# Hybrid decoder step: the router's last sums of squares by TensorE, the first expert weights split while the token rows form, and the gather's halves awaited one by one

**Profiler page.** How to read it: one execution, slowest core, us unless ns; L and a number is a source line. 1 busy time by engine, 2 the same in 40 slices (tenths; PEclk the granted TensorE clock), 3 DMA queues, 4 the chain that set the end, 5 groups by cost and what they waited for, 6 DMA issues and landing times.

```text
span 1538.7 us, 22985 instructions
## 1 busy us (share of the span) xinstructions
PE 1511.1 (98%) x8481; PEld 1198.3 (78%) x8481; DVE 1228.0 (80%) x1208; ACT 1009.6 (66%) x871; POOL 161.3 (10%) x206
## 2 busy tenths in 40 slices
PE   9999999999989999999999999999999999999997
PEld 7998999999988877776776776776776777777775
DVE  6958766646875668888888888888888888888888
ACT  5645533335545377787777778778778778778776
POOL 3033100002023250000000000000000000000010
PEclk9999999999999999999999999999999999999999
DMA  7466545455442679999999999999999999999993
GB/s 214 139 204 221 165 165 165 158 178 173 143 137 78 220 253 380 377 359 385 369 365 381 371 366 380 374 376 362 378 382 353 382 381 357 380 381 350 392 373 133
DMA packets 234263, 449.97 MB, mean 292 GB/s; under 512 B 16712, under 2 KB 83344, under 8 KB 234208
## 3 DMA queue, kind: packets, MB, share of 16 engines
q1 hardware_dynamic: 226208, 422.98, 76.7%
q0 software_dynamic: 7376, 24.53, 5.5%
q10 hardware_dynamic: 624, 1.70, 0.3%
HBM read 434.62 MB, written 14.57 MB: 292 GB/s over the span
## 4 chain that ended last, share of the span: by engine, by line
PE 94%; DVE 4%; ACT 1%; issue 1%; POOL 0%; DVEq 0%; POOLq 0%; ACTq 0%
PE bank L1075 29%; PE bank L1077 28%; PE bank L1076 28%; PE bank L1704 1%; PE bank L1307 1%; PE bank L1275 0%; DVE work L2209 0%; PE bank L1638 0%; PE bank L1618 0%; PE bank L1733 0%; PE bank L1035 0%; PE bank L1296 0%; DVE ring_lo L2250 0%; DVE ring_lo L2288 0%; PE bank L1534 0%
## 5 line engine op out<-in xcount | busy, mean ns | idle before, releaser
L2863 DVE TENSOR_TENSOR w_lo<-ring,w_hi 128x2048 fp32r<-128x2048 f32 x337 | 771.3, 2291 | 122.1 <-ACT w_hi L2117 120.5
L2117 ACT ACTIVATE w_hi<-ring 128x2048 fp32r<-128x2048 f32 x337 | 645.5, 1918 | 223.0 <-PE bank L1077 223.0
L1075 PE MATMUL bank<-w_hi,xg_hi 128*96 128x512 f32 x896 | 355.9, 397 | 1.0 <-DVE xg_lo L2873 1.0
L1077 PE MATMUL bank<-w_hi,xg_lo 128*96 128x512 f32 x896 | 353.5, 395 | 0.0
L1076 PE MATMUL bank<-w_lo,xg_hi 128*96 128x512 f32 x896 | 351.8, 393 | 0.0
L1077 PE MATMUL bank<-work_split,ring_lo 128*128 128x288 f32 x920 | 271.4, 295 | 0.0
L1075 PE MATMUL bank<-work_split 128*128 128x288 f32 x904 | 268.4, 297 | 2.5 <-DVE ring_lo L2250 1.2
L1076 PE MATMUL bank<-work_split 128*128 128x288 f32 x904 | 265.9, 294 | 0.0
L1077 PEld LDWEIGHTS bank<-w_hi,xg_lo 128*96 128x96 f32 x896 | 144.6, 161 | 63.0
L1075 PEld LDWEIGHTS bank<-w_hi,xg_hi 128*96 128x96 f32 x896 | 144.5, 161 | 61.3 <-DVE w_lo L2863 2.1
L1076 PEld LDWEIGHTS bank<-w_lo,xg_hi 128*96 128x96 f32 x896 | 145.0, 162 | 59.7
(11 more groups left out here) (458 smaller groups left out, 1618.0 us busy)
## 6 DMA issues: line engine op xcount, KB each, us to landing
ring<-in_moe_w_gu_dram SPq DMA_DIRECT2D x225, 1024.0 KB, 6.1
ring<-in_moe_w_down_dram SPq DMA_DIRECT2D x112, 1024.0 KB, 6.1
ring<-in_ffn_w_gu_dram SPq DMA_DIRECT2D x22, 1024.0 KB, 5.1
ring<-in_gla_w_in_dram SPq DMA_DIRECT2D x12, 1024.0 KB, 5.6
ring<-in_mlstm_w_in_dram SPq DMA_DIRECT2D x12, 1024.0 KB, 5.2
ring<-in_ffn_w_down_dram SPq DMA_DIRECT2D x8, 1024.0 KB, 5.1
out_dram<-work POOLq DMA_DIRECT2D x9, 512.0 KB, 4.3
work<-in_state_gla_S_dram POOLq DMA_DIRECT2D x8, 512.0 KB, 7.8
```

Source lines behind the costliest of these rows:

```text
L1075: pe.matmul(out, w_hi_, x_hi, start=first, stop=False, skip_group_check=True)
L1077: return pe.matmul(out, w_lo_, x_hi, start=False, stop=last, skip_group_check=True)
L2117: ac.activation(w_hi[:, j % SPLIT, :], src, ACT.Copy).then_inc(whi_ready, 1)
L2863: ve.tensor_tensor(w_lo[:, j % SPLIT, :], src, w_hi[:, j % SPLIT, :].bitcast(F32), ALU.subtract)\
```

**Old kernel.**

| | us |
|---|---|
| median of 3 runs (lowest, highest) | 1540.68 (1539.18, 1541.15) |
| profiled execution: its own time | 1540.53 |
| profiled execution: span of the trace | 1538.7 |
| TensorE busy | 1511.1 (98%) |
| TensorE weight load busy | 1198.3 (78%) |
| VectorE busy | 1228.0 (80%) |
| ScalarE busy | 1009.6 (66%) |
| GpSimd busy | 161.3 (10%) |

**Task.**

```python
h = rms_norm(x, norm_ffn[i])
probs = jax.nn.softmax((x @ w_router + b_router).astype(F32), axis=-1)   # x is h here
top_p, top_i = lax.top_k(probs, TOP_K)
top_p = top_p / jnp.sum(top_p, axis=-1, keepdims=True)
gates = jnp.sum(jax.nn.one_hot(top_i, N_EXPERTS, dtype=F32) * top_p[..., None], axis=-2)
for e in range(N_EXPERTS):
    y = y + (gates[..., e:e + 1] * swiglu(x, w_gu[e], w_down[e]).astype(F32)).astype(x.dtype)
```

**Patch.** The sums of squares of channel tiles 6 and 7 are no longer taken from token rows. ScalarE squares the tiles of `xT` into `hT` (`last_square`), ahead of each tile's copy, and TensorE multiplies them by a column of ones, 3 products a tile, into three free columns of bank `Mlog`, behind the logits. VectorE adds them in two instructions in place of one, after a wait for `Mlog`. `squares` moves to another part of the work area.

The high part of weight slot 0 moves up on ScalarE, to between the fifth and the sixth turned tile. Its low part is made in two halves on VectorE: one with `token_gain(7)` between the mean and the polish, one behind `chosen`. It was one instruction behind the gate table.

The gather becomes two parts: half 0, the gate columns, half 1. ScalarE writes `xg_hi` in place of VectorE, each half after its own bank, and ahead of the loop. In each turn of the loop TensorE awaits each half of the tokens ahead of the slot that multiplies it (slots 0 and 1), in place of both ahead of slot 0.

```diff
@@ -378,7 +378,7 @@
-        squares = area(6912, TT, D)
+        squares = area(8192, TT, D)
...
@@ -1220,6 +1221,11 @@
                     if kt == 0 and tt < 2:
                         mm.then_inc(split_used, 1)
                 if kt == KT - 1:
+                    for c in (KT - 2, KT - 1):
+                        pe.wait_ge(last_sq_ready, c - KT + 3)
+                        for tt, (t0, n) in enumerate(TS):
+                            mm = pe.matmul(bk[0:n, TT * NE + tt:TT * NE + tt + 1], hT[:, c, t0:t0 + n], ones[:, 0:1],
+                                           start=False, stop=(c == KT - 1), skip_group_check=True)
                     end(mm, "Mlog")
 
 
@@ -1628,24 +1634,19 @@
             for n in range(2):
                 pe.matmul(psum[uses["Mga1"][0]][:, 0:T], ones[:, :], going[:, :], start=True, stop=True)
 
-            def gather(bank_of):
-
-                for half in range(2):
-                    b = bank_of(half)
-                    for m in range(4):
-                        kt = 4 * half + m
-                        for tt in range(TT):
-                            mm = pe.matmul(psum[b][:, m * CAP:(m + 1) * CAP], h_tok[:, tt, kt * P:(kt + 1) * P], sel[:, tt, :],
-                                           start=(tt == 0), stop=(tt == TT - 1))
-                    mm.then_inc(bank_full[b], 1)
-
-            def first_bank(half):
-                begin(f"Mga{half}")
-                return uses[f"Mga{half}"][0]
+            def gather(half):
+
+                bk = begin(f"Mga{half}")
+                for m in range(4):
+                    kt = 4 * half + m
+                    for tt in range(TT):
+                        mm = pe.matmul(bk[:, m * CAP:(m + 1) * CAP], h_tok[:, tt, kt * P:(kt + 1) * P], sel[:, tt, :],
+                                       start=(tt == 0), stop=(tt == TT - 1))
+                end(mm, f"Mga{half}")
 
             pe.wait_ge(h_scaled, TT)
             pe.wait_ge(sel_ready, 1)
-            gather(first_bank)
+            gather(0)
 
             def item_rows(out):
 
@@ -1655,6 +1656,7 @@
 
             pe.wait_ge(gates_ready, 1)
             end(item_rows(begin("Mgt")), "Mgt")
+            gather(1)
             pe.wait_ge(items_ready, 1)
             n_items = pe.value_load(tab_i[0:1, 15:16], min_val=NE, max_val=NE + MORE)
 
@@ -1689,6 +1691,8 @@
                     b = (GB if kind == "g" else UB)[nth % 2]
                     pe.wait_ge(*loop_before(b, nth // 2, i))
                     for x in range(2):
+                        if kind == "g" and nth == 0:
+                            pe.wait_ge(*loop_before(GAB[x], 0, i))
                         hi, lo = parts(kind, nth, x)
                         for m in range(HALF):
                             kt = x * HALF + m
@@ -1733,8 +1737,6 @@
                             mm = pe.transpose(psum[b][:, m * CAP:(m + 1) * CAP], xg_tok[:, kt * P:(kt + 1) * P], ident[0:CAP, 0:CAP])
                         mm.then_inc(bank_full[b], 1)
 
-                for b in GAB:
-                    pe.wait_ge(*loop_before(b, 0, i))
                 project("g", 0)
                 project("u", 0)
                 for nth in range(1, STEPS):
...
@@ -2083,22 +2085,40 @@
             out_bits(1, 2)
 
 
+            def weight_hi(j, i, first=False):
+
+                src, s = expert_slot(j)
+                ac.wait_ge(slot_loaded[s], i * (16 * PER // RING) + 16 * (loads_before(s) + j // RING + 1))
+                if not first:
+                    split_free(ac, j, i)
+                ac.activation(w_hi[:, j % SPLIT, :], src, ACT.Copy).then_inc(whi_ready, 1)
+
             out_bits(1, 3)
             ac.wait_ge(tok_cleared, 2)
+
+            def last_square(kt):
+
+                ac.wait_ge(*copied(f"L1w{kt}"))
+                ac.activation(hT[:, kt, :], xT[:, kt, :], ACT.Square, bias=zero).then_inc(last_sq_ready, 1)
+
             for kt in range(KT):
                 if kt == KT - 3:
                     step(ac.activation(r_tok[:, :], par[:, 0:TT], ACT.Abs_reciprocal_sqrt, bias=zero))
+                    ac.wait_ge(olo_ready, KT * 2)
+                    weight_hi(0, 0, first=True)
+                if kt >= KT - 2:
+                    last_square(kt)
                 bk = take(f"Mx{kt}")
                 cols = slice(kt * P, (kt + 1) * P)
                 ac.activation(x_acc[:, 0:2, cols], bk[:, 0:2 * P].rearrange("p (a b) -> p a b", a=2), ACT.Copy)
                 free(ac.activation(x_acc[0:NSM, 2, cols], bk[0:NSM, 2 * P:3 * P], ACT.Copy), f"Mx{kt}")
-                if kt in (KT - 3, KT - 1):
-                    part, cols = (0, slice(0, (kt + 1) * P)) if kt < KT - 1 else (1, slice((KT - 2) * P, D))
+                if kt == KT - 3:
+                    cols = slice(0, (kt + 1) * P)
                     ac.wait_ge(*copied(f"Mx{kt}"))
                     ac.wait_ge(*copied(f"Mx{kt - 1}"))
                     for tt, (t0, n) in enumerate(TS):
                         ac.activation(squares[0:n, tt, cols], x_acc[0:n, tt, cols], ACT.Square, bias=zero[0:n],
-                                      accum_out=st[0:n, part, tt:tt + 1]).then_inc(rsq_ready, 1)
+                                      accum_out=st[0:n, 0, tt:tt + 1]).then_inc(rsq_ready, 1)
             ac.wait_ge(rmean_ready, 1)
             ac.activation(r_tok[:, :], st[:, 2, :], ACT.Abs_reciprocal_sqrt, bias=zero).then_inc(rinv_ready, 1)
             ac.wait_ge(r_ready, 1)
@@ -2108,16 +2128,10 @@
             ac.wait_ge(logit_ready, 1)
             ac.activation(st[:, 0, :], st[:, 5, :], ACT.Exp, bias=zero).then_inc(prob_ready, 1)
 
-            def weight_hi(j, i, first=False):
-
-                src, s = expert_slot(j)
-                ac.wait_ge(slot_loaded[s], i * (16 * PER // RING) + 16 * (loads_before(s) + j // RING + 1))
-                if not first:
-                    split_free(ac, j, i)
-                ac.activation(w_hi[:, j % SPLIT, :], src, ACT.Copy).then_inc(whi_ready, 1)
-
-            ac.wait_ge(*full("L1w7"))
-            weight_hi(0, 0, first=True)
+            for half in range(2):
+                ac.wait_ge(*full(f"Mga{half}"))
+                ac.activation(xg_hi[:, 4 * half:4 * half + 4, :],
+                              psum[uses[f"Mga{half}"][0]][:, 0:4 * CAP].rearrange("p (k c) -> p k c", k=4), ACT.Copy).then_inc(hi_ready, 1)
             ac.wait_ge(items_ready, 1)
             n_items = ac.value_load(tab_i[0:1, 15:16], min_val=NE, max_val=NE + MORE)
 
...
@@ -2788,6 +2802,15 @@
                 ve.tensor_tensor(h_tok[:, 0:2, cols], x_acc[:, 0:2, cols], g_ffn[:, cols].unsqueeze(1).broadcast_to([P, 2, P]), ALU.mult)
                 ve.tensor_tensor(h_tok[0:NSM, 2, cols], x_acc[0:NSM, 2, cols], g_ffn[0:NSM, cols], ALU.mult).then_inc(hg_ready, 1)
 
+            def weight_lo_half(x):
+
+                src, s = expert_slot(0)
+                cols = slice(x * SLOT // 2, (x + 1) * SLOT // 2)
+                ve.wait_ge(whi_ready, 1)
+                ins_ = ve.tensor_tensor(w_lo[:, 0, cols], src[:, cols], w_hi[:, 0, cols].bitcast(F32), ALU.subtract)
+                if x:
+                    ins_.then_inc(wlo_ready, 1)
+
             residual("L1w", (0, 1))
             out_lo(1, 3)
             ve.wait_ge(tok_cleared, 2)
@@ -2795,15 +2818,20 @@
             for m in range(2, KT):
                 residual("L1w", (m,))
                 for kt in token_after[m]:
-                    token_gain(kt)
-            ve.wait_ge(rsq_ready, 2 * TT)
-            step(ve.tensor_tensor(st[:, 2, :], st[:, 0, :], st[:, 1, :], ALU.add))
+                    if kt < KT - 1:
+                        token_gain(kt)
+            ve.wait_ge(rsq_ready, TT)
+            bk = take("Mlog")
+            step(ve.tensor_tensor(st[:, 2, 0:2], st[:, 0, 0:2], bk[:, TT * NE:TT * NE + 2], ALU.add))
+            step(ve.tensor_tensor(st[0:NSM, 2, 2:3], st[0:NSM, 0, 2:3], bk[0:NSM, TT * NE + 2:TT * NE + 3], ALU.add))
             ve.tensor_scalar(st[:, 2, :], st[:, 2, :], 1.0 / D, EPS, ALU.mult, ALU.add).then_inc(rmean_ready, 1)
+            token_gain(KT - 1)
+            ve.wait_ge(*full("L1w7"))
+            weight_lo_half(0)
             ve.wait_ge(rmean_ready, 1)
             ve.wait_ge(rinv_ready, 1)
             polish(st[:, 2, :], r_tok[:, :], st[:, 4, :], lambda ins_: ins_.then_inc(r_ready, 1))
             ve.wait_ge(r_ready, 1)
-            bk = take("Mlog")
             for tt, (t0, n) in enumerate(TS):
                 ins_ = stt(lg[0:n, tt, :], bk[0:n, tt * NE:(tt + 1) * NE], r_tok[0:n, tt:tt + 1], b_rt[0:n, :], ALU.mult, ALU.add)
             free_step(ins_, "Mlog")
@@ -2826,6 +2854,7 @@
             step(ve.tensor_tensor(oh2[:, :, :], e_no, spread(top_f[:, :, 1:2]), ALU.is_equal))
             ve.tensor_tensor(chosen[:, 0:2, :], oh1[:, 0:2, :], oh2[:, 0:2, :], ALU.add)
             ve.tensor_tensor(chosen[0:NSM, 2, :], oh1[0:NSM, 2, :], oh2[0:NSM, 2, :], ALU.add).then_inc(chosen_ready, 1)
+            weight_lo_half(1)
             bk = take("Mrank")
```

(3 more changed lines are left out.)

**Estimate beforehand.** TensorE was taken to bound the expert loop without slack, so its start sets the end. Slot 1's 3.3 us delay plus 1.2 for the clock made 4.5 us, 1545.2 us forecast, range 1542.3 to 1546.9.

**Effect.** The kernel needs nearly the same time, 0.36% more.

| | before | after |
|---|---|---|
| median of 7 runs each, us (lowest, highest) | 1541.15 (1539.18, 1543.26) | 1546.60 (1544.96, 1550.01) |
| ratio to before, 95% interval | | 1.0036 (1.0026, 1.0046) |
| span of the profiled execution, us | 1538.7 | 1543.1 |

The change makes the kernel slower by 0.36%, some 5.5 us. The forecast was 4.5 us, a time of 1545.2 and a range of 1542.3 to 1546.9. The measured 1546.6 lies near the upper end of that range.

A forecast was written before the change was run, and what follows sets the result against it.

The forecast's parts named there:

- Part 1, squares: Router, ahead of the mean: squares moved from ScalarE to TensorE, worth 0.3 us, between 0.4 and a loss of 0.1.
- the dearer bound: TensorE behind the logits: the squares' 12 records priced at the gather's step of 0.116 us, 1.4 us in all.
- The lower price: TensorE behind the logits: the squares' 12 records at 1.0 us, from six logit records taking 0.51 us.
- The gain of 0.3 us: VectorE's mean, ahead of the root: claimed 0.3 us earlier with the squares on TensorE.
- the sentence that called the ones filler: TensorE ahead of the gather: multiplied ones are filler, the true chain runs behind them from squares to ranks; no size given.
- Part 2, halves: VectorE: slot 0's first low half delays polish through gather 0.9 us (0.7 to 1.3); the second half adds 0 to 0.1.
- Part 3: TensorE's gather in two parts, gate columns (0.59 us) between: half 1 ready at 561.85, loop starts 0.2 us later.
- Part 4, ScalarE's series: Loop head: copy, table load, w_hi, w_lo queue behind Mga1, 6.2 us; slot 1 3.3 us later, TensorE stalls 3.1.
- that rival: ScalarE's loop entry: table load costs twice, another 1.28 us, 5.8 us slower in all, 1546.5; chance 0.07.
- Part 5, clock: TensorE behind the stall at slot 1: clock falls to 0.50 for some 3 us, costing 1.2 us (0 to 1.9).
- the clockless rival: TensorE at slot 1: the same 3.3 us delay but the clock holds, 1544.0; chance 0.22.
- Sum: Whole kernel: 3.3 us to slot 1 plus 1.2 for the clock, 4.5 us later, median 1545.2.

The follow-up runs named there:

- e_squares_only: The kernel before with only the squares of tiles 6 and 7 summed by TensorE, 11 filler products kept; ratio 1.0012 to before.
- c_lo_late: The changed kernel with token_gain(7) back in its old place and slot 0's low-part halves behind the marks and the pick; ratio 1.0048 to before.
- i_after_8: The changed kernel with 8 filler products of ones in place of 11, nothing else; one run, 1543.62 us against 1541.5 for before beside it.
- h_late_8: The changed kernel with nothing ahead of the polish and 8 filler products in place of 11; one run, 1547.51 us against 1541.5 for before.
- b_xg_vector: The changed kernel with xg_hi written by VectorE again, so ScalarE doesn't wait for the gather before the loop; ratio 1.0017 to before.
- f_wait_only: The kernel before with one added wait: ScalarE waits for the gather's second bank before entering the loop; ratio 1.0017 to before.

**Why the prediction was right, and where not.**

- **Part 1, squares.** Twelve records take 1.38 us, the dearer bound, not 1.0. The lower price came from the logits' 0.51 us on the chain. That leaves out their first weight load, which ran under the transposes. TensorE's weight loads of the changed kernel have the same pace for both:

```profile
545.24 0.68 PEld L1219 LDWEIGHTS bank<-w_rt,xT 128*128 128x128 f32 x6
545.94 1.36 PEld L1227 LDWEIGHTS bank<-ones,hT 128*128 128x128 f32 x12
```

From 545.24 to 545.94 it is 0.117 us a record, and 0.115 for the squares by the step of 1.38. The gain of 0.3 us was 0.04 (e_squares_only). The step that failed is the sentence that called the ones filler and left them out of the sum. In the earlier trace rows they end at 552.79; the marks end at 552.73. The two agreed to 0.06 us, so 1.38 us put ahead of the fillers delays the gather by 1.1 (e_squares_only).
- **Part 2, halves.** The polish came 1.1 us later (0.9 forecast), and the second half was hidden. But that this carries the gather with it was only half the truth: it is one of two delays of nearly equal size side by side, and either is enough (c_lo_late, i_after_8, h_late_8). In the execution profiled the fillers ended last: the ranks start at 552.76, and the marks were ready at 552.55. That the sum lost nothing by leaving the fillers out is luck: the squares ahead of the fillers move the gather by 1.12 us alone (e_squares_only), the late polish by 1.06 alone (i_after_8).
- **Part 3.** The gather's second half ended 1.6 us later than before against the mark (1.1 and 0.45 for the gate columns between), 1.35 forecast. Slot 0 began 0.2 us later, as forecast.
- **Part 4, ScalarE's series.** Right, and shown by taking it away (b_xg_vector) and by adding it alone (f_wait_only). It was mis-sized: 6.6 us, not 6.2, because the table load starts 0.52 us behind the end of the copy, where 0.1 was reckoned for entering the loop. TensorE's wait was 3.59 us, not 3.1, and slot 1 came 4.0 us later, not 3.3. The table load cost its 1.28 once. So that rival falls, although its time, 1546.5, is the nearest to the measured one. The drain of the Trainium skill's page ScalarE: Activation LUTs, What ACT_TABLE_LOAD costs, isn't seen here either: the load starts at 561.90 and the activation at 563.19, 0.01 us behind its end.
- **Part 5, clock.** It fell in the execution profiled and cost 1.5 to 1.7 us there, against b_xg_vector and i_after_8 (1.2 forecast). In i_after_8, a kernel with three fillers fewer and the same slot 1, it didn't fall. So the clockless rival isn't excluded for other executions of the changed kernel: its clock behind the stall was recorded in one of them only, and what the clock adds to the median of 1546.6 stays open.
- **Sum.** Against the mark the last product moved by 5.7 us. The forecast's 4.5 are 0.9 for the gather's start, 0.45 for its length, 1.95 for the way from its end to slot 1 (6.2 less the 4.27 of before) and 1.2 for the clock. Measured were 1.11, 0.52, 2.34 and 1.72. Each term was too small.

**What to carry to other kernels.**

Before moving a small job ahead of a loop, ask which engine's written order it puts a wait into, and what the first instruction behind that wait is: here the wait ahead of 0.5 us of copying held back a table load and a split that had been free. A stretch of filler work has a length; when something is put ahead of it or shortened behind it, it is on the chain, and it must be cut by as much. A chain that names only one cause may have a twin that ends at the same instant: take each away alone and then both before saying what either costs.

**What the runs showed of the hardware that I had not expected.**

The clock's fall isn't fixed by the length of the gap alone. It fell to 0.50 (1.2 GHz) with gaps of 2.20 us (f_wait_only), 3.59 (the changed kernel) and 3.84 (h_late_8, and c_lo_late with a low stretch twice as long), and didn't with 3.55 us (i_after_8) or with the gaps of 1.13 us and less in these kernels between the logits and slot 1. Nor does it fall at one place. In the changed kernel the products behind the gap, from 567.48 on, still have the step of 0.23, and the slower step begins at 568.95. In c_lo_late the fall comes inside the gap, ahead of the first product of slot 1 at 570.62:

```profile
569.00:570.00 1.00, 0.00 (x0) 0.64 0.00 0
```

At 1.2 GHz the step of the 512-column products is 0.427 us, 0.232 at 2.4. The float32 products with new weights for each record have one step here whether one column moves (0.115 us, the squares), eight (0.117, the logits) or 96 (0.116, the gather). ScalarE's way into the loop took 1.03 us both in the changed kernel and in f_wait_only, in which it waited for the gather; in the kernel before, the table load starts 0.02 us behind the activation ahead of it.
